# Second layer's experts: rows by indirect DMA, scatter tables by comparison, 16 weight slots

## What was changed

In the second layer the normalized rows are stored to HBM; VectorE finds the indices of the chosen tokens next to their affinities (as in the first layer), and GpSimd starts an indirect DMA for each expert's rows. The scatter table is made by VectorE at once in the form in which TensorE needs it, by comparing a constant row of token numbers (0 to 511, a new input of 256 KB) with the expert's token numbers and multiplying by the gates; the matmul that scatters stays. The ring has 16 slots in this layer instead of 12, the loop body four experts instead of two. The first layer's code is only rearranged into shared helpers. The diff, cut to its core:

```diff
-EXTRA = tuple(range(SLOTS, SLOTS + 6))
-FROM_W = 4
+EXTRA = {0: tuple(range(SLOTS, SLOTS + 6)), 1: tuple(range(SLOTS, SLOTS + 10))}
+SPARE = (("W", 0), ("W", 2048), ("W", 4096), ("W", 6144), ("HT", 0), ("HT", 2048), ("HT", 4096), ("W", 8192),
+         ("W", 10240), ("W", 18432))
+TURN = {0: 2, 1: 4}
...
+        r.widen(list(EXTRA[i]))
+        b.loop(); r.loop()
+        for e in range(TURN[i]):
+            r.add((i, e, "w"), 12)
+            if i == 0:
                 for m, s in (("G", "x"), ("U", "x"), ("G", "c"), ("U", "c"), ("T", "x"), ("XT", "x"), ("T", "c"),
                              ("Y", "x"), ("Y", "c"), ("XT", "c")):
                     b.add((i, e, m, s))
-            b.end(NE // 2); r.end(NE // 2)
+            else:
+                for m in ("G", "U", "XT", "T"):
+                    b.add((i, e, m, "x"))
+                if e % 2 == 0:
+                    b.add((i, "S", e), DC)
+                b.add((i, e, "Y", "x"))
+        b.end(NE // TURN[i]); r.end(NE // TURN[i])
...
+                n = TURN[i]
+                vacant_at = {EXTRA[i][0]: me.full((i, "out", 0), 0),
+                             EXTRA[i][4]: me.full((i, "ht"), 2 * (AC if i == 0 else TC) - 1)}
+                if i:
+                    vacant_at[EXTRA[i][7]] = (S["rows_stored"], 16 * (AC + TC))
+                    vacant_at[EXTRA[i][9]] = (S["idx_ready_x"], LAYERS)
...
+            pool.wait_ge(*me.full((1, "out", 0), 0))
+            pool.dma_start(TOKENS, I["tokens"]).then_inc(S["tokens_loaded"], 16)
+            for k in range(TC):
+                for j in range(2):
+                    pool.wait_ge(*me.read((1, "ht"), 2 * k + j))
+                pool.dma_start(by_token(h_rows["x"], "x")[:, k, :], LAY[1][0][:, k, :]).then_inc(S["rows_stored"], 16)
+            pool.wait_ge(S["rows_stored"], 16 * (AC + TC))
+            pool.wait_ge(*me.next("idx_ready_x"))
+            for e in range(NE + 1):
+                if e == 2:
+                    pool.wait_ge(*me.full((1, "first", "XT", "x")))
+                if e > 2:
+                    me.it = (e - 3) // TURN[1]
+                    pool.wait_ge(*me.full((1, (e - 3) % TURN[1], "XT", "x")))
+                    me.it = None
+                col = min(e, NE - 1)
+                pool.indirect_dma_start(F[1]["XGx"][e % 2], None, h_rows["x"],
+                                        bass.IndirectOffsetOnAxis(ap=FIND[1][3][:, 0, col:col + 1], axis=0))\
+                    .then_inc(S[f"gathered_x{e % 2}"], 16)
...
+                    for e in range(TURN[i]):
+                        gate(e, "x")
+                        across(e, "XT", "x", f["XSx"][(e + 1) % 2])
+                        across(e, "T", "x", f["ATx"][0])
+                        act.wait_ge(*me.full((i, e, "Y", "x")))
+                        b = me.bank((i, e, "Y", "x"))
+                        for q in range(SET["x"]["parts"]):
+                            r = slice(q * CAPX, q * CAPX + CAPX)
+                            last = act.activation(f["Yx"][(q + e) % 2][r, :], b[r, :], ACT.Copy)
+                        last.then_inc(me.freed((i, e, "Y", "x")), 1)
+                    me.end(NE // TURN[i])
...
-                def select(e_expr, par):
-
-                    v.tensor_copy(CUR[:, par:par + 1, :], PA[:, e_expr, :]).then_inc(me.stepped(), 1)
-                    dve.wait_ge(*me.steps())
-                    for k, s in enumerate(sets):
-                        o = SET[s]
-                        n, tc, q = o["n"], o["tc"], o["parts"]
-                        pos = CUR[:, par, o["t0"]:o["t0"] + tc]
-                        aff = CUR[:, par, AC + o["t0"]:AC + o["t0"] + tc]
-                        pt = E["P" + s].rearrange("p (t c) -> p t c", t=tc)
-                        io = iota[:, 0:n].unsqueeze(1).to_broadcast([P, tc, n])
-                        v.tensor_tensor(pt, io, pos.unsqueeze(2).to_broadcast([P, tc, n]), ALU.is_equal).then_inc(me.stepped(), 1)
-                        dve.wait_ge(*me.steps())
-                        pg = E["Pg" + s][:, par * tc * P:(par + 1) * tc * P].rearrange("p (t q c) -> p t q c",
-                                                                                      t=tc, q=q)
-                        for r in range(q):
-                            last = v.tensor_tensor(pg[:, :, r, :], pt, aff.unsqueeze(2).to_broadcast([P, tc, n]),
-                                                   ALU.mult)
-                            if r == q - 1:
-                                last.then_inc(S["sel_ready"], 1)
-
...
+                    for r in range(cap // 8):
+                        c0 = j * CAPX + 8 * r
+                        top = TOPV[:, c0:c0 + 8]
+                        v.max(top, aff).then_inc(me.stepped(), 1)
+                        dve.wait_ge(*me.steps())
+                        v.max_index(TOPI[:, c0:c0 + 8], top, aff).then_inc(me.stepped(), 1)
+                        dve.wait_ge(*me.steps())
+                        if r < cap // 8 - 1:
+                            v.match_replace(aff, top, aff, -1.0).then_inc(me.stepped(), 1)
...
+                with dve.Fori(0, NE // TURN[i]) as it:
+                    me.begin(it, {})
+                    for e in range(TURN[i]):
+                        dve.wait_ge(*me.read((i, e, "G", "x")))
+                        dve.wait_ge(*me.full((i, e, "U", "x")))
+                        b = me.bank((i, e, "U", "x"))
+                        v.tensor_tensor(F[1]["ACTx"][0], b[:, :], F[1]["SGx"][0], ALU.mult).then_inc(
+                            me.freed((i, e, "U", "x")), 1)
+                        if e % 2 == 0:
+                            dve.wait_ge(*me.read((i, "S", (e + 2) % 4), DC - 1, before=e == 0))
+                            for c in range(DC):
+                                add_back((i, "S", e), c, c, mod2[:, i, 0, 5, :], "x")
+                        for q in range(SET["x"]["parts"]):
+                            r = slice(q * CAPX, q * CAPX + CAPX)
+                            col = bass.ds(it * TURN[i] + e, 1)
+                            last = v.tensor_scalar(F[1]["PTx"][(q + e) % 2][r, :], TOKENS[r, :], TOK[r, 0, col],
+                                                   GATE[r, 0, col], ALU.is_equal, ALU.mult)
+                        last.then_inc(S["pt_ready"], 1)
+                    me.end(NE // TURN[i])
+                dve.wait_ge(*me.read((i, "S", 2), DC - 1, after=NE // TURN[i]))
...
-                        b = me.bank((i, e, "XG", s))
-                        pt = E["P" + s].rearrange("p (t c) -> p t c", t=o["tc"])
-                        for k in range(o["tc"]):
-                            last = token_parts(s, b, pt[:, k, :], HTOK[:, o["t0"] + k, :], k == 0, k == o["tc"] - 1)
-                        last.then_inc(me.fills((i, e, "XG", s)), 1)
...
+                with pe.Fori(0, NE // n) as it:
+                    me.begin(it, {})
+                    for e in range(n):
+                        product(e, 0, "G", "x", f["XSx"][e % 2], [((i, (e - 1) % n, "XT", "x"), 0, e == 0)])
+                        product(e, 1, "U", "x", f["XSx"][e % 2])
+                        given = 16 * (NE // 2 + 1) if (e + 1) % 2 == 0 else 16 * (NE // 2)
+                        pe.wait_ge(S[f"gathered_x{(e + 1) % 2}"], it * 32 + 16 * ((e + 1) // 2 + 1) + given)
+                        across(e, "XT", "x", f["XGx"][(e + 1) % 2])
+                        across(e, "T", "x", f["ACTx"][0], [((i, e, "U", "x"), 0, False)])
+                        if e % 2 == 0:
+                            pe.wait_ge(S["pt_ready"], it * n + (e + memsets))
+                            scatter((i, "S", e), [((i, k % n, "Y", "x"), 0, e == 0) for k in (e - 2, e - 1)])
+                        product(e, 2, "Y", "x", f["ATx"][0], [((i, e, "T", "x"), 0, False)], e % 2)
+                    pe.wait_ge(*me.full((i, n - 1, "Y", "x")))
+                    pe.sem_inc(me.used_up(*spent.pop(0)), 1)
                     assert not spent
+                    me.end(NE // n)
+                for k in (2, 3):
+                    pe.wait_ge(*me.read((i, k, "Y", "x"), after=NE // n))
+                pe.wait_ge(S["pt_ready"], NE + memsets)
```

More of the change, by code:

```diff
@@ L256, in plan @@
             b.at[((i, "ht"), k)] = b.next_step()
[L257 to L266, removed]
+        for s in sets:
+            b.add((i, "idx"), 1)
+            b.at[((i, "idx"), s)] = b.at.pop(((i, "idx"), 0))
+        for s in sets:
+            b.add((i, "first", "XT", s))
+        r.widen(list(EXTRA[i]))
[3 more added lines that the diff above has]
+            if i == 0:
                 for m, s in (("G", "x"), ("U", "x"), ("G", "c"), ("U", "c"), ("T", "x"), ("XT", "x"), ("T", "c"),
@@ L269, in plan @@
                     b.add((i, e, m, s))
-            b.end(NE // 2); r.end(NE // 2)
-            r.narrow(SLOTS)
[L272 to L303, removed]
+            else:
[5 more added lines that the diff above has]
+        b.end(NE // TURN[i]); r.end(NE // TURN[i])
+        if i == 0:
```

(242 more changed lines are left out.)

245 lines of the change are left out of this document (38 added, 207 removed).

## What the kernel has to compute

```python
def expert_choice_ffn(h, w_router, w_gate, w_up, w_down):
    B, n, D = h.shape                                   # 1, 512, 1024
    cap = EC_CAPACITY_FACTOR * n // N_EXPERTS           # 64
    logits = jnp.einsum('bnd,de->bne', h, w_router).astype(jnp.float32)
    aff = jax.nn.softmax(logits, axis=-1)
    g, idx = lax.top_k(aff.transpose(0, 2, 1), cap)
    xs = jax.vmap(lambda hb, ib: hb[ib])(h, idx)
    a = jnp.einsum('becd,edf->becf', xs, w_gate)        # each weight 1024 x 1024 per expert
    u = jnp.einsum('becd,edf->becf', xs, w_up)
    y = jnp.einsum('becf,efd->becd', jax.nn.silu(a) * u, w_down)
    y = y * g[..., None].astype(y.dtype)
    return jax.vmap(lambda yb, ib: jnp.zeros((n, D), yb.dtype).at[ib.reshape(-1)].add(yb.reshape(-1, D)))(y, idx)
```

## Where the time went without the edit

| | before |
|---|---|
| time, median of 3 | 2806.1 us |
| time of the profiled execution | 2805.18 us |
| its span in the trace | 2803.2 us |
| mean granted TensorE clock | 0.984 |
| TensorE busy (matmul) | 2659.7 us, 95% |
| VectorE busy | 884.6 us, 32% |
| ScalarE busy | 456.7 us, 16% |
| DMA, whole span | 607.32 MB, 217 GB/s |
| DMA, slices 35 to 39 of 40 (the second layer's experts) | 409 to 417 GB/s, 9 tenths or more busy |

### One profiled run, no edit

How to read it: one execution, slowest core, us unless ns; L and a number is a source line. 1 busy time by engine, 2 the same in 40 slices (tenths; PEclk the granted TensorE clock), 3 DMA queues, 4 the chain that set the end, 5 groups by cost and what they waited for, 6 DMA issues and landing times.

```text
span 2803.2 us, 30624 instructions
## 1 busy us (share of the span) xinstructions
PE 2659.7 (95%) x12572; PEld 1246.5 (44%) x12572; DVE 884.6 (32%) x1698; ACT 456.7 (16%) x958; POOL 108.0 (4%) x109
## 2 busy tenths in 40 slices
PE   7999999999999999998969999999799969999999
PEld 3543444444444445755534444444455523333333
DVE  5444432378853002264140000000225242222222
ACT  2121222010010011133121111111213321111110
POOL 1000000000000000000011111111000000000000
PEclk9999999999999999999989999999899989999999
DMA  8622312345556211110249999999511039999996
GB/s 325 236 94 94 113 45 88 106 162 227 225 225 225 75 60 60 38 61 1 77 171 403 404 403 401 398 403 404 161 61 46 30 137 380 417 409 416 417 416 253
DMA packets 156860, 607.32 MB, mean 217 GB/s; under 512 B 12592, under 2 KB 80816, under 8 KB 98352
## 3 DMA queue, kind: packets, MB, share of 16 engines
q1 hardware_dynamic: 144624, 574.52, 52.4%
q0 software_dynamic: 10704, 27.89, 3.4%
q10 hardware_dynamic: 1456, 3.86, 0.4%
HBM read 594.67 MB, written 17.32 MB: 218 GB/s over the span
## 4 chain that ended last, share of the span: by engine, by line
PE 70%; issue 15%; DMA 8%; DVE 5%; ACT 2%; SPq 0%; POOL 0%; DVEq 0%; POOLq 0%; ACTq 0%
PE ps L1777 68%; DMA expert_sums_x<-W 5%; DMA ring<-in_w_in 1%; DVE stat L1306 1%; PE ps L1783 1%; DMA rev_rows<-rev_bias 1%; ACT W L877 1%; DVE W L1750 0%; PE ps L2400 0%; DVE prods L1149 0%; PE ps L2356 0%; DVE XC L1466 0%; DVE W L1635 0%; DVE W L1633 0%; DVE W L1638 0%
## 5 line engine op out<-in xcount | busy, mean ns | idle before, releaser
L1777 PE MATMUL ps<-HT,ring 128*128 128x512 f32 (+1 forms) x2128 | 864.2, 567 | 17.1 <-DMA ring<-in_w_in 6.0
L1777 PE MATMUL ps<-W 128*64 128x512 f32 (+7 forms) x3000 | 596.5, 503 | 26.4 <-ACT W L890 7.5
L1777 PEld LDWEIGHTS ps<-HT,ring 128*128 128x128 f32 x2128 | 405.8, 192 | 467.1 <-issue 451.7
L1777 PE MATMUL ps<-ring,W 128*64 128x512 f32 (+3 forms) x3168 | 467.0, 491 | 4.3 <-issue 2.6
L1777 PEld LDWEIGHTS ps<-W 128*64 128x64 f32 (+4 forms) x3000 | 238.8, 138 | 343.7 <-issue 292.5
L1777 PE MATMUL ps<-W,ring 128*128 128x512 f32 (+2 forms) x736 | 317.0, 592 | 2.4 <-DVE W L1375 1.2
L1777 PEld LDWEIGHTS ps<-ring,W 128*64 128x64 f32 (+2 forms) x3168 | 174.6, 126 | 275.9 <-issue 244.2
L1149 DVE CUSTOM_DVE_ANT_0 prods<-ring,cond,pcol 128x1024 f32<-128x1024 f32 x208 | 266.9, 1283 | 31.0 <-DMA ring<-in_w_ada_first 13.8
L1777 PEld LDWEIGHTS ps<-W,ring 128*128 128x128 f32 (+2 forms) x736 | 135.3, 184 | 183.0 <-issue 183.0
L1466 DVE SCALAR_TENSOR_TENSOR XC<-ps,mod,XC 128x512 f32<-128x512 f32 (+1 forms) x128 | 90.6, 716 | 352.6 <-PE ps L1777 318.5
L1660 DVE TENSOR_TENSOR W<-ps,W 128x512 f32<-128x512 f32 (+1 forms) x32 | 17.9, 558 | 509.9 <-PE ps L1777 509.9
(11 more groups left out here) (215 smaller groups left out, 1348.7 us busy)
## 6 DMA issues: line engine op xcount, KB each, us to landing
ring<-in_w_gate SPq DMA_DIRECT2D x139, 1024.0 KB, 9.0
ring<-in_w_up SPq DMA_DIRECT2D x75, 1024.0 KB, 11.5
W<-in_w_up SPq DMA_DIRECT2D x64, 1024.0 KB, 12.6
W<-in_w_down SPq DMA_DIRECT2D x64, 1024.0 KB, 11.6
HT<-in_w_down SPq DMA_DIRECT2D x64, 1024.0 KB, 12.1
ring<-in_ada_w SPq DMA_DIRECT2D x48, 1024.0 KB, 7.6
ring<-in_w_in SPq DMA_DIRECT2D x30, 1024.0 KB, 5.7
ring<-in_w_ada_rest SPq DMA_DIRECT2D x16, 1024.0 KB, 6.2
```

The lines of the kernel that those rows point to most:

```text
L1777: ins = nc.tensor.matmul(o, l, r, start=start, stop=stop)
```

## Timing with the edit

Change in run time: -0.84%.

The changed kernel takes 2782.0 us (median of four runs, 2781.2 to 2784.0) against 2805.7 us before in the same job; the ratio is 0.9916, 95% interval 0.9899 to 0.9933, so 0.8% less and clear of the noise. The span of the profiled execution is 2779.4 us instead of 2803.2, 23.8 us less.

A forecast was written before the change was run, and what follows sets the result against it. Weight transfers were to bound the second layer's expert loop after the change: start 2309 us plus 452 us, last tile near 2763, matmuls to 2766, tail 12.6, span 2779, plus 2.9 outside: 2782 us, range 2766 to 2798.

The forecast's parts named there:

- The cause: Second layer's expert loop turns from TensorE-bound to DMA-bound at nearly the old pace, about 30.8 us an expert against 30.3.
- TensorE's saving: Second layer's loop: one-hot gather matmuls (3.5 us) and four table transposes (0.6 us) go, leaving about 26.2 us an expert.
- The price of the gather: Second layer's loop: an added gather of 0.26 MB per expert, priced at 1.0 us from the first layer's software queue.
- The start of the stream: Second layer's loop starts at 2309 us instead of 2306; 176 tiles follow in 452 us, the last landing near 2763.
- The end: After the last tile: matmuls end near 2766 us, a 12.6 us tail gives span 2779, plus 2.9 us outside.
- The deeper ring: Before the second layer's loop: sixteen tiles may already be there when it starts, so 176 follow.
- The way to slower: Gathers queue behind weight tiles; first products at 2320 us, 1.3 us more per expert, ending near 2811 us; slower 0.08.

## Review

### Why the prediction was right, and where its sum was not

**The cause.** The forecast was that the change takes work off TensorE in a loop where the DMA engines are already full, so that the loop turns from one bound by TensorE to one bound by weight transfers at nearly the old pace, and only the lead can be won: the time by which the transfers end ahead of TensorE. That is what happened, and the experiments show both halves of it. Before: with a third of the stage's weight bytes left out, the old kernel took 2806.1 us, the same; TensorE bounded it. After: with three of eight feature blocks of each expert's down product left out, 24 us less of TensorE's busy time, the new kernel took 2781.9 us, the same; with a third of the weight bytes left out it took 2745.3 us, 36.7 us less. The main cause of the outcome is the transfers' rate, 421 GB/s in the new loop and at most 423 over 40 us of the old one: an expert takes 30.5 us where it took 30.3, so the change's 23.7 us come from the lead (17.5 us, as TensorE now follows the transfers at once) and from a stream that ends 5 us earlier, the rest from the work behind the loop; another 36.7 us are held back.

**TensorE's saving.** Forecast: 4.1 us per expert, 30.3 to 26.2. Measured where nothing else binds: 26.1 us at the start of the new loop, and 26.4 throughout when a third of the weight bytes is left out. Right, and mostly not collected.

**The price of the gather.** Forecast: 1.0 us of all DMA engines per expert, scaled by bytes from the first layer's mix of gathers and adding scatters. Measured: 0.7 us (1.7% of 40 us). So an expert's 12.84 MB take 12.84 / 0.421 = 30.5 us, not 30.8, which the 122.0 us between issues four experts apart confirm, and the 14.67 experts still to come when the ring is full take 447 us, not 452.

**The start of the stream.** This is the step of the sum that failed: the forecast put the first product at 2309 us and let the remaining 176 tiles follow in 452 us without a pause. That sum gives 2761 us for the last tile; it said 2763, without a reason for the 2 us, as if the transfers resumed at 2311 us. The DMA view of 2300 to 2320 us in the changed kernel (0.5 us a slice) shows what came in its place:

```profile
GB/s 426 377 475 393 410 459 410 426 410 426 426 393 377 361 16 0 0 0 0 0 106 180 238 0 0 0 0 98 180 66 393 344 459 459 213 311 295 393 311 426
```

At 2307 us the 16 slots are full; the first tile after that is issued at 2313.0 us, when TensorE has used one up, and the rate is near 400 GB/s for the first time at 2315. TensorE is slow just then: it had waited 7.5 us for the gather, and its granted clock from 2309 to 2311.5 us is 0.50, the lower of its two levels, so the first tile keeps it for 3.6 us. By the right price per expert and the forecast's start, the last tile would have landed at 2309.4 + 2 + 447 = 2758 us; it landed at 2765.7, some 7 us later. Measured against 421 GB/s, 3.8 us of this are lost from 2311.5 to 2320 us (232 GB/s), 1.4 from 2320 to 2360 (406 GB/s), and 2 in the last slices before the landing (303, 123 and 8 GB/s in slices of 1 us). The forecast of 2763 lay nearer only because the gather's price was too high.

**The end.** Forecast: TensorE ends 3 us behind the last tile, 12.6 us follow, and 2.9 us lie outside the span. Measured: 2.0 us, 11.7 us and, within the profiled run, 1.8 us (the 2.9 subtracted one run's span from the median of others). That the forecast of 2782 us meets the measured 2782.0 us so closely is luck: 5 us too many for the stream's length, 7 too few for its pauses and 2 too many at the end cancel.

**The deeper ring.** Forecast: four more tiles ahead of the loop are four fewer behind its start, 10 us by the sum's own rate, with nothing set against them. With 12 slots in place of 16 the new kernel took 2788.9 us: 6.8 us more, not 10. The tiles in flight delay the first gather (6.1 us to land, 3.4 without them), and with it the loop, by 2.7 us; the 0.5 us between 7.3 and 6.8 is within the spread of the runs (2787.9 to 2792.8 us with 12 slots). The first product, forecast 3 us later than in the old kernel, started 3.4 us later.

**The way to slower** that the forecast named was that gathers queue behind the weight tiles, start the loop at 2320 us and add 1.3 us per expert. It did not come true: the loop starts at 2309.4 us, a later gather lands in 6.9 us while a weight tile beside it needs 28, and TensorE never waited for one after the first. The Trainium skill, DMA: Bandwidth & Descriptors, section Queues, rings and completion order, says that each DMA engine goes round its queues packet by packet, by which a gather on another queue need not wait for the tiles ahead of it; the 6.9 us beside 28 agree.

### What to carry to other kernels

When one engine's loop runs with the DMA engines full beside it, price the next limit before taking work away: here 4.1 us of TensorE's work per expert were saved, and in the steady state nothing of it showed (30.5 us an expert against 30.3), because the weights did not come faster. What remains to gain is the time by which the transfers end ahead at the end of the loop (20 us here), plus whatever more can be loaded before it starts; beyond that only fewer bytes helped here. To tell which of two full engines binds, take work from one at a time: a third of the weight bytes out of the old kernel (2806.1 us, no change), matmuls out of the new one (2781.9 us, no change) and bytes out of the new one (2745.3 us) settled it.

### What had not been expected

- A deeper prefetch delays what shares the engines with it: the first gather took 6.1 us with weight tiles of the four added slots in flight (4.7 and 7.1 us in two more runs with 16 slots) and 3.4 us with none, and about a quarter of the prefetch's 10 us went there.
- A full DMA share is no proof of a DMA bound: the old kernel moved 413 GB/s from 2500 to 2600 us with no TensorE wait for a tile, and with a third of the bytes gone it moved 274 GB/s there and took as long.
- With three blocks of the down product left out, TensorE was busy 80 and 85 us of 100 from 2500 to 2700 us, and its granted clock stood at 0.97 there; in the changed kernel, at 86 and 89 us, it was 1.00. While tiles paced the loop this cost nothing. It did at the end: after a stretch in which TensorE was busy 7.0 of 11 us (9.2 in the changed kernel), the granted clock from 2766 to 2770 us was 0.58, close to the lower of the two levels, and the last eight instructions took 3.5 us instead of 2.0.
